# Key, query, value and gate products in one phase, with the first attention placed between them

**Trace summary.** How to read it: one execution, slowest core, us unless ns; L and a number is a source line. 1 busy time by engine, 2 the same in 40 slices (tenths; PEclk the granted TensorE clock), 3 DMA queues, 4 the chain that set the end, 5 groups by cost and what they waited for, 6 DMA issues and landing times.

```text
span 2065.8 us, 26148 instructions
## 1 busy us (share of the span) xinstructions
PE 1976.2 (96%) x9064; PEld 1634.8 (79%) x9064; DVE 1453.0 (70%) x1691; ACT 1192.5 (58%) x1234; POOL 13.5 (1%) x37
## 2 busy tenths in 40 slices
PE   7999999999797999999999999999999989879998
PEld 7998888888576888888878888888888877557887
DVE  5565555465555888888888888888888864557653
ACT  5544444465334677677767777776776754325532
POOL 2000000000000000000000000000000000000000
PEclk9999999999657999999999999999999999659999
DMA  7655655555105999999999999999999925005551
GB/s 249 191 187 195 188 185 193 185 185 163 41 7 212 346 375 318 376 332 360 359 332 374 322 371 347 346 374 319 374 343 349 361 84 184 1 11 183 184 183 41
DMA packets 233364, 502.35 MB, mean 243 GB/s; under 512 B 14156, under 2 KB 54176, under 8 KB 233296
## 3 DMA queue, kind: packets, MB, share of 16 engines
q1 hardware_dynamic: 232304, 499.70, 68.7%
q0 software_dynamic: 688, 0.70, 0.2%
q10 hardware_dynamic: 304, 1.05, 0.1%
HBM read 500.35 MB, written 1.05 MB: 243 GB/s over the span
## 4 chain that ended last, share of the span: by engine, by line
PE 87%; DVE 7%; ACT 3%; issue 2%; DMA 0%; DVEq 0%; ACTq 0%
PE G L1096 22%; PE G L1098 22%; PE G L1097 22%; PE SM L1096 4%; PE SM L1098 4%; PE SM L1097 4%; PE T L1058 3%; PE SM L1365 1%; PE SM L1328 1%; PE G L1312 1%; PE T L1383 1%; DVE work_r L1881 1%; ACT e_high L532 1%; DVE e_low L537 1%; PE SM L1235 1%
## 5 line engine op out<-in xcount | busy, mean ns | idle before, releaser
L537 DVE TENSOR_TENSOR e_low<-e_arrived,e_high 128x2048 fp32r<-128x2048 f32 x338 | 755.8, 2288 | 80.6 <-ACT e_high L532 80.6
L532 ACT CAST e_high<-e_arrived 128x2048 fp32r<-128x2048 f32 x338 | 624.3, 1911 | 4.3 <-PE SM L1098 3.0
L375 DVE TENSOR_TENSOR dense_low<-dense_raw,dense_high 128x2048 fp32r<-128x2048 f32 (+1 forms) x127 | 269.5, 2155 | 155.1 <-ACT dense_high L362 155.0
L1096 PE MATMUL G<-e_high,work_r 128*128 128x512 f32 x896 | 361.4, 403 | 3.7 <-DVE routing L1899 3.7
L1098 PE MATMUL G<-e_high,work_r 128*128 128x512 f32 x896 | 350.6, 391 | 0.0
L1097 PE MATMUL G<-e_low,work_r 128*128 128x512 f32 x896 | 349.7, 390 | 0.0
L1096 PE MATMUL G<-dense_high,xT_hi_all 128*128 128x512 f32 (+1 forms) x832 | 320.5, 385 | 16.3 <-DVE dense_low L375 9.8
L1097 PE MATMUL G<-dense_low,xT_hi_all 128*128 128x512 f32 (+1 forms) x832 | 314.4, 378 | 0.0
L1098 PE MATMUL G<-dense_high,xT_lo_all 128*128 128x512 f32 (+1 forms) x832 | 314.1, 377 | 0.0
L362 ACT CAST dense_high<-dense_raw 128x2048 fp32r<-128x2048 f32 (+1 forms) x127 | 223.5, 1800 | 96.3 <-PE G L1098 96.0
L1096 PEld LDWEIGHTS G<-e_high,work_r 128*128 128x128 f32 x896 | 169.0, 189 | 40.7 <-issue 7.7
(11 more groups left out here) (285 smaller groups left out, 1976.3 us busy)
## 6 DMA issues: line engine op xcount, KB each, us to landing
e_arrived<-in_m_w_in_dram SPq DMA_DIRECT2D x448, 512.0 KB, 4.8
e_arrived<-in_m_w_out_dram SPq DMA_DIRECT2D x224, 512.0 KB, 4.7
dense_raw<-in_a_w_in_dram SPq DMA_DIRECT2D x32, 768.0 KB, 4.8
dense_raw<-in_f_w_in_dram SPq DMA_DIRECT2D x44, 512.0 KB, 4.6
dense_raw<-in_w_up_dram SPq DMA_DIRECT2D x16, 1024.0 KB, 5.2
dense_raw<-in_w_down_dram SPq DMA_DIRECT2D x16, 1024.0 KB, 4.9
dense_raw<-in_a_w_out_dram SPq DMA_DIRECT2D x12, 1024.0 KB, 5.0
dense_raw<-in_f_w_out_dram SPq DMA_DIRECT2D x11, 1024.0 KB, 5.0
```

The lines of the kernel that those rows point to most:

```text
L375: ins = nc.vector.tensor_tensor(unit_place(n, dense_low)[:, 0:w], unit_place(n, dense_raw)[:, 0:w], high_place(n)[:, 0:w].bitcast(F32), AL ...
L532: nc.scalar.copy(e_hi_unit(n), e_raw(n, e_arrived)).then_inc(e_hi, 1)
L537: nc.vector.tensor_tensor(e_raw(n, e_low), e_raw(n, e_arrived), e_hi_unit(n).bitcast(F32), ALU.subtract).then_inc(e_lo, 1)
L1096: nc.tensor.matmul(bank, x_hi, w_hi, start=start, stop=False)
```

**Old kernel.**

| what | value |
|---|---|
| time, median of 3 runs | 2064.41 us (2063.17 to 2069.0) |
| profiled execution | 2067.68 us, span 2065.8 us |
| TensorE busy | 1976.2 us (96%) |
| VectorE busy | 1453.0 us (70%) |
| ScalarE busy | 1192.5 us (58%) |
| granted TensorE clock, mean | 0.949 of full speed |

**Reference program.**

```python
k, v = split(rms_norm(h, kv_norm_g) @ kv_w)          # and 16 forget logits per token
k = rms_norm(k, k_norm_g)                            # per head
cum = cumsum(log_sigmoid(forget_logits + kv_b_f))    # along the tokens
q, gate = split(rms_norm(h, b_norm_g) @ b_w_in)
q = rms_norm(q, q_norm_g)                            # per head
logits = q @ k.T * 64 ** -0.5 + cum_i - cum_j        # causal
o = softmax(logits) @ v * sigmoid(gate)
h = h + o @ b_w_out
```

**Change tried.** The phases `kv` and `qg` become one phase `qk` of eight slabs in the order K K Q Q V V G G. Each slab's products are made tile by tile (all of tile 0, then all of tile 1), into two PSUM banks instead of four; the other two are for the attention's logits. The heads of a slab are normalised and transposed during the next slab (slabs 1 to 4). The 35 steps of the attention's pipeline (32 and 3 to drain) are spread over the products from the start of slab 5 to three quarters of slab 7. ScalarE squares the heads for their norm (VectorE did it before), the maximum gives its negative at once, and the gate is a tanh, applied with a half each to the output and the gate, for half a head range at a time. The gated output's parts go to `hT` in place of `xT`, so that its transposes and the first products of `bo` overlap.

```diff
+QKVG = ("K", "K", "Q", "Q", "V", "V", "G", "G")
+STEPS_FROM, STEPS_TO, STEPS = 5 * 16, 7 * 16 + 12, 2 * HEADS + 3
+def steps_before(at):
+    return min(max(at - STEPS_FROM, 0), STEPS_TO - STEPS_FROM) * STEPS // (STEPS_TO - STEPS_FROM)
...
 # ScalarE
+            for s in range(qk.slabs):
+                for q in range(4):
+                    if q % 2 == 0:
+                        make_high(act, (qk.first + 2 * (s + 1) if s < qk.slabs - 1 else bo.first) + q // 2)
+                    if q == 0 and 1 <= s <= 4:
+                        take_root(2 * 8)
+                    if q == 3 and 1 <= s <= 4:
+                        for g in range(4 * (s - 1), 4 * s):
+                            head_copy(g)
+                    for u in range(steps_before(16 * s + 4 * q), steps_before(16 * s + 4 * q + 4)):
+                        step(u)
+                    if s == 0 and q == 2:
+                        softplus(...)
+                    if q % 2:
+                        qk_copy(s, q // 2)
...
 # TensorE
+            for s in range(qk.slabs):
+                for q in range(4):
+                    c, part = q // 2, q % 2
+                    n = qk.first + 2 * s + part
+                    split_ready(n)
+                    w_hi, w_lo = high_place(n), low_place(n)
+                    if s == 0:
+                        pe.wait_ge(tc[part], base // 2 + c + 1)
+                    elif part == 0:
+                        pe.wait_ge(qk.done, 2 * (s - 1) + c + 1)
+                    for kk in range(4):
+                        k = 4 * part + kk
+                        ins = three_products(G[c][:, :], ...)
...
+                        for u in range(steps_before(16 * s + 4 * q + kk), steps_before(16 * s + 4 * q + kk + 1)):
+                            step(u)
+                    if s == 0 and q == 0:
+                        added_turns(4, base, 1)
+                    elif s == 0 and q == 2:
+                        forget_logits()
+                    elif s == 1 and q == 0:
+                        forget_sums()
+                    if 1 <= s <= 4 and q >= 2:
+                        for g in range(4 * (s - 1) + 2 * (q - 2), 4 * (s - 1) + 2 * (q - 1)):
+                            head_turns(g)
+                    if s == 7 and q == 3:
+                        for j in range(2):
+                            gated_turns2(j)
...
 # TensorE, one step
+            def step(u):
+                if u < 2 * HEADS:
+                    hd, q = u // 2, u % 2
+                    nk = P * (q + 1)
+                    if u == 0:
+                        copied(tc, qk_base + 16)
+                    if u >= 2:
+                        pe.wait_ge(att1.p_ready, u - 1)
+                    nc.tensor.matmul(G[2 + u % 2][:, 0:nk], hT[0:AUG, HEADS + hd, q * P:(q + 1) * P], hT[0:AUG, hd, 0:nk],
+                                     start=True, stop=True).then_inc(att1.full, 1)
...
 # VectorE
+            for s in range(qk.slabs):
+                for q in range(4):
+                    if q % 2 == 0:
+                        make_low(dve, (qk.first + 2 * (s + 1) if s < qk.slabs - 1 else bo.first) + q // 2)
+                    if q == 0 and 1 <= s <= 4:
+                        head_sums(s - 1, 1)
+                        head_norms(s - 1)
+                    if q == 3 and 1 <= s <= 4:
+                        for g in range(4 * (s - 1), 4 * s):
+                            head_copy(g)
+                    if s == 7 and q == 2:
+                        for c in range(NT):
+                            gate_half(0, c)
+                    for u in range(steps_before(16 * s + 4 * q), steps_before(16 * s + 4 * q + 4)):
+                        step(u)
+                    if q == 2 and s < 4:
+                        head_sums(s, 0)
+                    if q == 2 and s == 0:
+                        forget()
```

More of the change, by code:

```diff
@@ L348, in folded @@
             ph = phase_of(n)
-            if ph not in (kv, qg):
+            if ph is not qk:
                 return None
-            at = (GC["kv"] if ph is kv else GC["b"]) + 4 * ((n - ph.first) % 2)
+            at = GC["kv" if QKVG[(n - ph.first) // 2] in "KV" else "b"] + 4 * ((n - ph.first) % 2)
             return [gains[:, at + kk:at + kk + 1] for kk in range(4)]
@@ L405, in build @@
         att1, att2, mls = Attention("att1"), Attention("att2"), Attention("mlstm")
+        head_squared = sem("head_squared")
+        head_summed = sem("head_summed")
+        sums_copied = sem("sums_copied")
+        ones_ready = sem("ones_ready")
+        heads_ready = sem("heads_ready")
+        att_gated = sem("att_gated")
         weights_ready = sem("mlstm_weights_ready")
@@ L858, in _ @@
             rest_high(fo)
-            norm(4, turned, base, None, after=kv)
+            norm(4, turned, base, None, after=qk)
             base += 4
[L863 to L868, removed]
-                    act.wait_ge(rstd_ready, 4 + c + 1)
[L870 to L881, removed]
@@ L882, in _, with qk_copy @@
-            take_root(2 * 2 * HEADS)
-            for g in range(16):
+            att_base = base + 16
+            def qk_copy(s, c):
+                n = 2 * s + c
+                what, half = QKVG[s], QKVG[:s].count(QKVG[s])
+                act.wait_ge(qk.full, n + 1)
+                if s == 0:
+                    act.wait_ge(rstd_ready, 4 + c + 1)
+                if what in "KQ":
+                    at = (KA if what == "K" else QA) + 8 * half * AUG
+                    dst = work[:, c, at:at + 8 * AUG].rearrange("p (h e) -> p h e", e=AUG)[:, :, 0:HD]
+                    nc.scalar.mul(dst, G[c][:, :].rearrange("p (h e) -> p h e", e=HD), rstd[:, c:c + 1])
+                    if s:
+                        act.wait_ge(head_summed, n - 1)
+                    nc.scalar.activation(xn[:, 0, c * BANK:(c + 1) * BANK], G[c][:, :], ACT.Square, scale=rstd[:, c:c + 1]
+                                         ).then_inc(qk.done, 1)
+                elif what == "V":
+                    nc.scalar.mul(work[:, c, VA + half * BANK:VA + (half + 1) * BANK], G[c][:, :], rstd[:, c:c + 1]).then_inc(qk.done, 1)
+                else:
+                    if s == 6 and c == 0:
+                        act.wait_ge(half_rstd_ready, 1)
+                    nc.scalar.activation(work[:, c, GA + half * BANK:GA + (half + 1) * BANK], G[c][:, :], ACT.Tanh,
+                                         scale=half_rstd[:, c:c + 1]).then_inc(qk.done, 1)
@@ L887, in _ @@
                         gains[0:AUG, GC["kq"] + g // 8:GC["kq"] + g // 8 + 1]))
[L888 to L904, removed]
@@ L906, in _ @@
-            attention(att1, 2 * HEADS, turned, turned_copied, base)
-            base += 2 * HEADS
-            high_norm_copies(turned, base, None)
+            def step(u):
+                if u < 2 * HEADS:
+                    nk = P * (u % 2 + 1)
+                    act.wait_ge(att1.max_ready, u + 1)
+                    if u >= 4:
+                        act.wait_ge(turned, att_base + u - 3)
+                    nc.scalar.activation(xn_all[:, (u % 4) * S:(u % 4) * S + nk], G[2 + u % 2][:, 0:nk], ACT.Exp, scale=-1.0,
+                                         bias=nmax[:, u:u + 1], accum_out=rowsum[:, u:u + 1]).then_inc(att1.p_ready, 1)
+                w = u - 2
+                if 0 <= w < 2 * HEADS and w % 2:
+                    if w >= 4:
+                        act.wait_ge(att1.out_full, w - 3)
+                    odd_turn(turned, turned_copied, att_base + w, lambda bank: nc.scalar.copy(turned_p[:, w % 4, :], bank[:, 0:S]))
@@ L909, in _, with gated_high @@
+            base = att_base + 2 * HEADS
+            def gated_high(j):
+                act.wait_ge(turned, base + j + 1)
+                nc.scalar.copy(hT_hi[:, 2 * j:2 * j + 2, :], T[j % 2][:, :].rearrange("p (k s) -> p k s", k=2)).then_inc(split_copied, 1)
+            for j in range(4):
+                gated_high(j)
             base += 4
@@ L989, in _, with attention @@
             base += 16
+            def attention(att, units, tf, tc, base):
+                for u in range(units + 2):
+                    if u < units:
+                        nk = P * (u % 2 + 1)
+                        act.wait_ge(att.max_ready, u + 1)
+                        if u >= 4:
+                            act.wait_ge(tf, base + u - 3)
+                        nc.scalar.activation(xn_all[:, (u % 4) * S:(u % 4) * S + nk], G[u % 4][:, 0:nk], ACT.Exp,
+                                             bias=nmax[:, u:u + 1], accum_out=rowsum[:, u:u + 1]).then_inc(att.p_ready, 1)
+                    w = u - 2
+                    if w >= 0 and w % 2:
+                        if w >= 4:
+                            act.wait_ge(att.out_full, w - 3)
+                        odd_turn(tf, tc, base + w, lambda bank: nc.scalar.copy(
+                            xT_all[:, (w % 4) * S:(w % 4 + 1) * S], bank[:, 0:S]))
             attention(att2, 2 * ATT_H, turned2, turned2_copied, base)
@@ L1277, in _ @@
```

(223 more changed lines are left out.)

93 lines of the change are left out of this document (28 added, 65 removed).

**Estimate beforehand.** Slab products were taken as bounded by TensorE, the work from 521 us as a serial chain. Savings of 21 + 4 + 2 = 27 us less 9 us for the clock left 18 us: 2046 us, range 2027 to 2062.

**Outcome.** About level: a run takes 0.32% more time than it did.

The changed kernel takes 2071.47 us (median of 12 runs, 2070.86 to 2073.37), the kernel before 2064.9 us (median of 12 runs, 2063.17 to 2069.0). The ratio is 1.0032 with a 95% interval of 1.0023 to 1.004: the change makes the kernel slower, by about 6.6 us. The profiled execution took 2072.99 us, with a span of 2071.3 us.

A forecast was written before the change was run, and what follows sets the result against it.

The forecast's parts named there:

- The serial chain of 89 us: From 521 us: 24.0 us head preparation, 58.0 us attention at half clock, 7.0 us transposes and splits, to go between products.
- The attention: Its steps, put between the slab products, were to cost 37 us instead of 58, saving 21 us.
- a few microseconds in most slabs: TensorE's forecast waits during the attention, as ScalarE and VectorE take splits, copies and steps in a fixed order.
- The clock: Waits and small products in six slabs were to cause stretches of slower products, charged at 9 us against the saving.
- Head preparation: In four slabs its chain outlasts the 48 covering products; 5 us waiting each, 20 us instead of 24, saving 4 us.
- The end: Last gate and split of the gated heads: about 5 us instead of 7, saving 2 us.
- The strongest way to the other side: Half clock in three attention slabs costs 30 us, head-slab waits 10; about 2077 us; chance of slower 0.12.

**Why the prediction was wrong.**

The main cause of the measured outcome: in the merged phase the splits of the next weight unit, 2.6 us on ScalarE and then 2.7 us on VectorE, stand in both queues ahead of the attention's steps and of the head work, so TensorE stands still for 3.5 to 5.0 us in every half slab of the attention and for 2.6 to 3.6 us in each head slab, and then its products run at half clock for a while. With the splits cut into pieces and put between the steps, VectorE's a quarter of a slab later, the stage of slabs 5 to 7 fell from 102 to 67 us and the kernel from 2071.5 to 2037.6 us, which is 26.5 us less than the kernel before (2064.1 us).

From the first k product to the first product of the output projection the kernel before took 183.6 us and the changed one 190.6 us. In both, 87 us are the 384 products of the eight slabs at 0.227 us each. What they do not cover was about 96.5 us before: 8 us between the products and the serial tail of 88.5 us, from the head preparation to the output projection. It is about 103.4 us after, nearly all of it between the products.

- *The serial chain of 89 us behind the products was rightly read as what the change could hide.* With the pieces spread, three slabs' products and all steps together took 67 us, of which TensorE was busy for 64.5 at full clock.
- *The attention was priced at 37 us between the products; its waits are the term that failed first.* The 102 us of slabs 5 to 7 are 32.7 us of slab products (144 at 0.227 us), 31.8 us of the attention's own products at full clock (TensorE was busy for 64.5 us with the pieces spread, less the 32.7), 24.8 us in which TensorE stands still, and 12.7 us of lower clock (77.2 - 64.5). The forecast had 28 us of products, and so 9 us of waits, "a few microseconds in most slabs". The trace has six waits there of 23.9 us in all. Both tiles of each slab meet a block, the four pieces of a split in a row, so there are two waits in a slab, and each lasts most of the time of both splits together, because VectorE's low part waits for ScalarE's high part of the same unit (3.58 us idle, then 2.74 us work). With the blocks dissolved the cost of the attention was 67 - 33 = 34 us, the end included: the 37 us would have been about right for a kernel without the blocks.
- *The clock was charged with 9 us; this is the other term that failed.* The sign and the mechanism were right, the size was not. The granted clock was 0.83 over the 102 us and 0.90 over the 82 us of slabs 0 to 4. By the busy time of TensorE it cost 12.7 us in the former and 8.0 us in the latter (69.7 us against 61.7 with the head work put ahead of the splits), about 21 us in all. With products put into five of the waits the clock rose to 0.98 in the attention slabs, and 11.4 us came back, net of any time that the added products cost. Waits and clock together came out about 28 us above their terms, and the kernel 25 us above the forecast.
- *Head preparation was said to shrink from 24 to 20 us, as 5 us of waiting in each of four slabs.* The waits were 2.6 to 3.6 us, 11.5 us in all, less than forecast; but the clock took 8.0 us more behind them, and so nothing was gained: with the steps moved behind the products, so that only the merged phase and the heads were left of the change, the first logits product started at 544.5 us against 543.4 before, and that kernel took 2063.97 us against 2064.1. The chain through the splits was rightly seen here. That it followed from the order alone was not: with the head work put ahead of the splits the first five slabs fell from 82 to 62.5 us and the kernel to 2053.4 us.
- *The end, from the last gate product to the output projection, was put at 5 us in place of 7.* It took 2.2 us (615.00 to 617.24), better than forecast and too little to matter.
- *The strongest way to the other side was named as waits in the head slabs and half clock in the attention slabs, at 2077 us.* That is the side on which the time ended, at 2071.5 us. Its reason was half right: it blamed the small steps for the clock, but with the waits filled the same small steps ran at 0.98.

The Trainium skill, "TensorE: Matmul & The Clock Gate", section "Architectural detail: the array is 16× 32×32, not 1× 128×128", calls the queues of ScalarE and VectorE strictly first in, first out. The trace agrees: the maximum of a step began at 535.99 us, right behind the split, though TensorE had made its logits at 529.87 us.

**What to carry to other kernels.**

When work of one chain is put between the products of another, cost it by the queues of the helper engines and not by their load: VectorE was busy for 44 of 102 us and yet was what TensorE waited for. Put what is needed only in the next stage (here the next weight split) in small pieces behind or between what TensorE needs now, and let the second engine of a pair work on what the first finished a while ago. No run joins the split pieces with the head work put first; if both gains add, an estimate from the two runs is 2071.5 - 33.8 - 18.1, about 2020 us. Price a TensorE wait with the half clock that follows it, and check that stretch in the windows.

**What the runs showed of the hardware.**

Waits as short as 2.6 us were followed by half clock: TensorE stood from 488.5 to 491.12 us, then its products ran 0.43 us apart until about 495.5 us. These are the products on both sides of that wait in the kernel after, and the windows around it (columns as above):

```profile
488.10 0.39 PE L1162 MATMUL G<-dense_high,xT_lo_all 128*128 128x512 f32 x1
491.12 1.07 PE L1122 MATMUL T<-ident,work_all 128*66 128x128 f32 x8 [2.64 <-DVE work_all L1917]
491.94 0.54 PE L1160 MATMUL G<-dense_high,xT_hi_all 128*128 128x512 f32 x1
492.28 0.63 PE L1161 MATMUL G<-dense_low,xT_hi_all 128*128 128x512 f32 x1
492.71 0.63 PE L1162 MATMUL G<-dense_high,xT_lo_all 128*128 128x512 f32 x1
```

```profile
488.00:490.00 2.00, 0.49 (x3) 0.06 (x1) 1.51 (x8) 1.76 (x4) 0.00 (x0) 1.00 0.18 23
490.00:491.00 1.00, 0.00 (x0) 0.00 (x0) 1.00 (x4) 1.00 (x3) 0.00 (x0) 1.00 0.76 229
491.00:492.00 1.00, 0.88 (x9) 0.88 (x9) 0.07 (x1) 1.00 (x2) 0.00 (x0) 1.00 1.05 410
492.00:494.00 2.00, 2.00 (x8) 1.57 (x7) 1.91 (x3) 0.74 (x2) 0.00 (x0) 0.55 0.49 186
494.00:496.00 2.00, 2.00 (x7) 1.61 (x6) 2.00 (x4) 0.00 (x0) 0.00 (x0) 0.59 0.00 0
496.00:498.00 2.00, 2.00 (x15) 1.71 (x14) 0.82 (x2) 0.57 (x1) 0.00 (x0) 1.00 0.16 20
```

The granted clock, which has two levels (1.2 and 2.4 GHz, 0.50 and 1.00), falls here only after TensorE is at work again: 0.55 and 0.59 are means of the two. Around the longer wait of 3.63 us in slab 1 (until 455.95 us) it fell while TensorE still stood:

```profile
454.00:456.00 2.00, 0.05 (x1) 0.05 (x2) 1.82 (x6) 2.00 (x5) 0.00 (x0) 0.67 0.95 359
456.00:458.00 2.00, 2.00 (x9) 1.77 (x10) 1.31 (x2) 0.75 (x3) 0.00 (x0) 0.50 0.39 151
```

Either way the cost shows in the products behind the wait. Whether a stretch brings the clock down is not fixed by the code alone: the 32 products of 16 columns for the forget logits were followed by a clock of 1.00 in the kernel after (products 0.23 us apart, 439.72 to 439.95 us), and by 0.50 in the kernel with the pieces (0.43 us apart, 441.18 to 441.61 us), whose code is the same up to there.

The other surprise is the attention's small products: alone they ran at a granted clock of 0.50 in the kernel before and 0.54 with the steps behind the products, although TensorE's records are busy for 54 to 55 of 58 us; between slab products, with the pieces spread, the same ones ran at 1.00. No run shows why.
